# Attention of a transformer block on one core: where a head's value products and output rows run on TensorE, and when the next head's row maxima are taken

### Which function is being tuned?

```
def attend(q_nope, q_rope, k_nope, k_rope, v):
    s = einsum('bqhd,bkhd->bhqk', q_nope, k_nope) + einsum('bqhr,bkr->bhqk', q_rope, k_rope)
    p = softmax(s.astype(float32) * MLA_SCALE, axis=-1).astype(v.dtype)
    return einsum('bhqk,bkhd->bqhd', p, v)
```

### Which lines change?

Four things change together.

- In `todo` the eight `scores` of the next head stand at items 0, 2, 5, 7, 9, 11, 13, 15 (before: 0, 2, 5, 8, 10, 13, 16, 18), and `max_rows(h+1, 0)` ahead of item 10 (before 12). The five `weigh` of half 1 are then no longer parted by `scores`.
- `output_rows(h, 0)` moves from item 8 to item 15, behind the last `scores` and ahead of `weigh` of half 1; `output_rows(h-1, 1)` moves from the head's beginning to behind `project_k`.
- The result of `output_rows` goes to bank R0, which the transposed maxima use too, with waits both ways; `weigh` waits for `values_out` in place of `output`.
- VectorE and ScalarE follow. VectorE: `output(h-1, 1)` moves behind maximum 0; maxima 2 and 3, then `max_rows(h+1, 0)`, `q_lo(h+1)`, maxima 4 to 7, and `output(h, 0)` last. ScalarE: `sums_inverse(h-1, 1)` moves behind exponential 9, `sums_inverse(h, 0)` behind the last.

```
 sums_inverse (ScalarE):
-    act.activation(inv[0:VH, :], PS[VH:P, O0, :], ACT.Ln).then_inc(s_ls, 1)
+    act.activation(inv[0:VH, :], PS[VH:P, R0, :], ACT.Ln).then_inc(s_ls, 1)
 body (ScalarE):
     mixer_rstd(h)
-    if not (isinstance(h, int) and h == 0):
-        sums_inverse(h - 1, 1)
     exps(h, 0, 4)
...
     exps(h, 4, NT)
+    if not (isinstance(h, int) and h == 0):
+        sums_inverse(h - 1, 1)
     if more:
         head_v(h + 1, 1 - j)
-    exps(h, NT, NT + 3)
+    exps(h, NT, NST)
     sums_inverse(h, 0)
-    exps(h, NT + 3, NST)
 output (VectorE):
-    dve.tensor_tensor(dst, PS[0:VH, O0, :], inv[0:VH, :], ALU.mult).then_inc(s_o, 1)
+    dve.tensor_tensor(dst, PS[0:VH, R0, :], inv[0:VH, :], ALU.mult).then_inc(s_o, 1)
 body (VectorE):
-    if not first:
-        output(h - 1, 1 - j, 1)
     max_rows(h, j, 1)
     mixer_gate(h)
     if more:
         k_lo(h + 1, 1 - j)
-        maxima(h + 1, 0, 2)
+        maxima(h + 1, 0, 1)
+    if not first:
+        output(h - 1, 1 - j, 1)
+    if more:
+        maxima(h + 1, 1, 2)
     values_out(h, 0)
     if more:
         maxima(h + 1, 2, 4)
+        max_rows(h + 1, 1 - j, 0)
+        q_lo(h + 1, 1 - j)
+        maxima(h + 1, 4, NQ)
     output(h, j, 0)
-    if more:
-        maxima(h + 1, 4, 5)
-        q_lo(h + 1, 1 - j)
-        maxima(h + 1, 5, 6)
-        max_rows(h + 1, 1 - j, 0)
-        maxima(h + 1, 6, NQ)
 max_rows (TensorE):
+    if not (isinstance(h, int) and h == 0):
+        pe.wait_ge(s_o, 2 * h + (half - 1))
 weigh (TensorE), i == 0:
-    pe.wait_ge(s_o, 2 * h + (half + 1))
+    if half == 1 or not (isinstance(h, int) and h == 0):
+        pe.wait_ge(s_ov, 2 * h + half)
 output_rows (TensorE):
+    pe.wait_ge(s_nr, 2 * h + (2 if last else 3 + half))
+    pe.wait_ge(s_o, 2 * h + (half + 1))
...
-    pe.matmul(PS[0:VH, O0, :], pair_i[:, :], oT[:, :], start=True, stop=True)
-    mm = pe.matmul(PS[VH:P, O0, :], ones[:, :], acc[half][:, :], start=True, stop=True)
+    pe.matmul(PS[0:VH, R0, :], pair_i[:, :], oT[:, :], start=True, stop=True)
+    mm = pe.matmul(PS[VH:P, R0, :], ones[:, :], acc[half][:, :], start=True, stop=True)
 body (TensorE):
     max_rows(h, 1)
-    if not (isinstance(h, int) and h == 0):
-        output_rows(h - 1, 1)
     for n in range(4):
         key_scores(h, j, n)
     if more:
         project_k(h + 1, 1 - j)
+    if not (isinstance(h, int) and h == 0):
+        output_rows(h - 1, 1)
...
-    slot = {0: 0, 2: 1, 5: 2, 8: 3, 10: 4, 13: 5, 16: 6, 18: 7}
+    slot = {0: 0, 2: 1, 5: 2, 7: 3, 9: 4, 11: 5, 13: 6, 15: 7}
     for n, (half, which) in enumerate(todo):
-        if n == 8:
-            output_rows(h, 0)
         if more and n in slot:
             scores(h + 1, 1 - j, slot[n])
-        if more and n == 12:
+        if more and n == 10:
             max_rows(h + 1, 0)
+        if n == 15:
+            output_rows(h, 0, not more)
...
-output_rows(HEADS - 1, 1)
+output_rows(HEADS - 1, 1, True)
```

More of the change, by code:

```diff
@@ L1413, in weigh, with output_rows @@
                         mm.then_inc(s_pv, 1)
-                def output_rows(h, half):
+                def output_rows(h, half, last=False):
+                    pe.wait_ge(s_nr, 2 * h + (2 if last else 3 + half))
+                    pe.wait_ge(s_o, 2 * h + (half + 1))
                     pe.wait_ge(s_ov, 2 * h + (half + 1))
                     pe.wait_ge(s_acc, 18 * h + (9 * half + 9))
-                    pe.matmul(PS[0:VH, O0, :], pair_i[:, :], oT[:, :], start=True, stop=True)
-                    mm = pe.matmul(PS[VH:P, O0, :], ones[:, :], acc[half][:, :], start=True, stop=True)
+                    pe.matmul(PS[0:VH, R0, :], pair_i[:, :], oT[:, :], start=True, stop=True)
+                    mm = pe.matmul(PS[VH:P, R0, :], ones[:, :], acc[half][:, :], start=True, stop=True)
                     mm.then_inc(s_ot, 1)
```

### Where does the old version spend its time?

How to read it: one execution, slowest core, us unless ns; L and a number is a source line. 1 busy time by engine, 2 the same in 40 slices (tenths; PEclk the granted TensorE clock), 3 DMA queues, 4 the chain that set the end, 5 groups by cost and what they waited for, 6 DMA issues and landing times.

```text
span 2477.0 us, 34693 instructions
## 1 busy us (share of the span) xinstructions
PE 2359.8 (95%) x12126; PEld 1657.5 (67%) x12126; DVE 1583.2 (64%) x1915; ACT 1078.9 (44%) x1384; POOL 528.2 (21%) x494
## 2 busy tenths in 40 slices
PE   5999988999989869999999999999999999999996
PEld 3997674555547646676675778778668668668774
DVE  3232766677747667786786876555555555549998
ACT  3332333444443245564564554333323323337775
POOL 0000041656575021121121111110110110102123
PEclk8999999999999979999999999999999999999998
DMA  8450031000013467897987987889987977979996
GB/s 296 154 197 2 27 97 72 8 4 7 15 41 123 155 235 251 299 319 247 308 308 246 327 281 270 299 295 343 353 277 284 351 246 293 343 245 386 382 387 217
DMA packets 241283, 556.80 MB, mean 225 GB/s; under 512 B 27793, under 2 KB 32306, under 8 KB 240082
## 3 DMA queue, kind: packets, MB, share of 16 engines
q1 hardware_dynamic: 225536, 509.10, 57.4%
q0 software_dynamic: 12832, 46.27, 7.1%
q10 hardware_dynamic: 2834, 0.36, 0.1%
HBM read 519.92 MB, written 35.36 MB: 224 GB/s over the span
## 4 chain that ended last, share of the span: by engine, by line
PE 57%; DMA 2%; DVE 1%; issue 1%; ACT 1%; POOL 1%; DVEq 0%; ACTq 0%; POOLq 0%
PE PS L2290 29%; PE PS L2304 14%; PE PS L2285 6%; PE PS L2299 3%; DMA acc_dram<-y,idxs 2%; PE PS L2261 1%; PE PS L2250 1%; PE PS L2275 1%; ACT wh L2433 1%; DVE wl L2549 1%; POOL var L2234 0%; PE PS L2271 0%; DVE hid L2567 0%; DVE y L2612 0%; ACT hid L2445 0%
## 5 line engine op out<-in xcount | busy, mean ns | idle before, releaser
L2549 DVE TENSOR_TENSOR wl<-w,wh 128x2048 fp32r<-128x2048 f32 x312 | 713.5, 2289 | 242.7 <-ACT wh L2433 241.6
L2433 ACT ACTIVATE wh<-w 128x2048 fp32r<-128x2048 f32 x312 | 597.6, 1916 | 409.0 <-PE PS L2290 301.9
L2290 PE MATMUL PS<-wh,xTh 128*128 128x512 f32 x1088 | 352.9, 406 | 0.0
L2290 PE MATMUL PS<-wl,xTh 128*128 128x512 f32 x1088 | 336.6, 391 | 0.0
L2290 PE MATMUL PS<-wh,xTl 128*128 128x512 f32 x1088 | 336.1, 390 | 0.0
L2181 POOL COPY idxg<-tokens 128x1 int32 (+1 forms) x47 | 32.1, 701 | 1059.9 <-PE PS L2250 985.2
L2290 PEld LDWEIGHTS PS<-wh,xTh 128*128 128x128 f32 x1088 | 200.9, 189 | 63.0 <-issue 21.1
L2290 PEld LDWEIGHTS PS<-wl,xTh 128*128 128x128 f32 x1088 | 204.8, 188 | 44.0
L2290 PEld LDWEIGHTS PS<-wh,xTl 128*128 128x128 f32 x1088 | 204.8, 188 | 43.5
L2285 PE MATMUL PS<-w,xTr 128*64 128x512 f32 (+1 forms) x1088 | 181.0, 519 | 0.0
L2304 PE MATMUL PS<-wh,hTh 128*128 128x512 f32 x544 | 178.3, 409 | 1.8 <-DVE hTl L2542 1.8
(11 more groups left out here) (442 smaller groups left out, 3478.0 us busy)
## 6 DMA issues: line engine op xcount, KB each, us to landing
w<-in_w_gu_dram SPq DMA_DIRECT2D x544, 512.0 KB, 11.3
w<-in_w_down_dram SPq DMA_DIRECT2D x136, 1024.0 KB, 12.4
later_wmod<-in_w_mod_dram SPq DMA_DIRECT2D x8, 2048.0 KB, 8.1
wmod<-in_w_mod_dram SPq DMA_DIRECT2D x8, 1024.0 KB, 14.2
x<-in_x_dram SPq DMA_DIRECT2D x8, 512.0 KB, 7.6
rowm<-rowm_dram SPq DMA_DIRECT2D x16, 256.0 KB, 3.3
w_out<-in_w_out_dram SPq DMA_DIRECT2D x1, 4096.0 KB, 12.8
ox<-in_x_dram SPq DMA_DIRECT2D x8, 512.0 KB, 4.1
```

The source lines that it names most:

```text
L2290: mm = pe.matmul(PS[:, b[g], :], x[part.n][:, k, :], ws[s][:, kk, g, :], start=False, stop=end and x is xTl)
L2433: act.activation(wh[c % SLOTS][:, :], w[c][:, :], ACT.Copy).then_inc(s_hi, 1)
L2549: dve.tensor_tensor(wl[c % SLOTS][:, :], w[c][:, :], wh[c % SLOTS][:, :].bitcast(F32), ALU.subtract).then_inc(s_lo, 1)
```

### What were the times without the change?

| | us |
|---|---|
| time, median of 3 runs | 2475.81 (2473.62 to 2480.71) |
| the profiled execution | 2479.17 |
| its span | 2477.0 |
| TensorE matmul busy | 2359.8 (95%), 12126 instructions |
| VectorE busy | 1583.2 (64%) |
| ScalarE busy | 1078.9 (44%) |
| GpSimd busy | 528.2 (21%) |

### What happened to the run time?

New time over old: 1.0139, so slower.

The changed kernel takes 2511.35 us (median; 2509.73 to 2519.17, 6 runs) against 2476.66 for the kernel before on the same chips (6 runs): a ratio of 1.0139, 95% interval 1.0127 to 1.0151. It is 35 us slower. The forecast was 2513, with 2495 to 2530 as its range.

The account below looks back on a forecast made before the run. The prediction took TensorE's instruction order to bound the attention (busy 39.54 of 40 us). +25.6 us from order and waits plus +11 from clock falls made +36.6 on the median 2475.8: 2512.4, say 2513 us, range 2495 to 2530.

Parts of the forecast that it names:

- The stays: TensorE's spells of half-width products: four of eight go in heads 1 to 6; 28 x 0.37 = 10.4 us saved.
- (a) The front: Head's start to project_k: it waits for q_rope, delayed by GpSimd's first add, starting at +9.58 us; before, +9.47.
- (b): From project_k to scores 2: the k_lo wait of 0.43 goes, output_rows adds 0.86; scores 2 at +23.27 us.
- (c) The loop: scores 2 to 7, two items apart: four of five steps take 2.45 us, 0.38 of it idle.
- (d) The long wait: scores 4 to 5: max_rows and q_lo precede maximum 4 on VectorE; step of 5.36 us, 3.2 idle.
- (e) The end: From scores 7 to the next project_q: 6.1 us, with no wait for maximum 7.
- Without the clock: Attention's sum before any clock fall: heads 1 to 6 +25.0, head 0 +3.6, head 7 -3.0, together +25.6 us.
- (f) The clock: Behind the long wait the clock falls in 7 of 10 heads, 2.3 us each: +11 us over seven heads.
- The last head: Head 7, its end set by GpSimd's adds, which start earlier: -3.0 us, range 0 to -4.
- Rival 1: Clock stays up in nearly all heads: +25.6 us, 2501 in all; chance 0.22.
- rival 2: Clock falls in every head and for longer: +25.6 + 7 x 3, 2522 us or more; chance 0.12.
- Rival 3: Faster: the scores loop has slack and the saved stays count, -10.4 - 3.0, 2462 us; chance 0.04.

Follow-up runs that it names:

- front alone: Kernel before, with output_rows of half 1 behind project_k and in R0, ScalarE's and VectorE's work on it moved along: 2479.44 us, ratio 1.0003.
- the add held back: front alone, plus GpSimd's first add of each half 0 waiting until q_rope is over: 2472.73 us, ratio 0.9986 to the kernel before.
- the gap filled: Changed kernel plus eleven full-width products, never read, in the long wait ahead of scores 5: 2506.25 us, ratio 1.0109 to the kernel before.
- the last kernel: Changed kernel with five key sets before project_k, GpSimd's first add held back, last mixer_gate operation, scores, max_rows and q_lo re-placed: 2464.86 us, 0.995 of before.

### Why was the prediction right?

The runs can be stacked: each step differs from the next by one main part. For heads 1 to 6, per head: front alone 40.72 - 40.10 = +0.62; `output_rows` of half 0 joined with `weigh` 40.43 - 40.72 = -0.29 (-0.37 without head 6, which waited 0.4 for `output`); slots two apart with two more stays gone (and `q_lo` later), 41.34 - 40.43 = +0.91; `max_rows` and `q_lo` ahead of maximum 4, 44.06 - 41.34 = +2.72; the clock 45.55 - 44.06 = +1.49. The sum is 5.45. Six heads of it are 32.7 us, head 0 adds 4.25, the last head gives 2.4 back, and 0.8 us of the difference arose before the attention's first head: 35.3.

- *The stays (10.4 us saved).* The price of 0.37 was right. It counts only where TensorE has no wait behind it; the removed one in the front became a wait.
- *(a) The front.* `project_k` at +9.57 for +9.58, idle 1.24, and the lengthened operation with 1.51 for the 1.6 expected, all from reading head 0 of the kernel before, which already had the new order there. That the collision with GpSimd's add is the cause was an argument then; the run with the add held back shows it. The Trainium skill's rule (SBUF — State Buffer, Who interferes with whom), that a VectorE instruction with two inputs in SBUF contends with a GpSimd instruction that reads SBUF, agrees, also for `mixer_gate`'s two large operations: 0.69 became 1.54 and 1.58, while `k_lo`, with one input in PSUM, kept its 0.82. The prediction's own counterexample was thin: in head 0 before, the `q_rope` operation with one input in PSUM had only its last 0.2 us beside the add.
- *(b)* `scores` 2 at +23.07 for +23.27; no wait for `k_lo`, as said.
- *(c) The loop.* 2.43 to 2.45 for `scores` 2 to 3 and 3 to 4 in every head, as read. The two steps behind the long wait took 2.45 to 3.79 at the lower clock; with the gap filled they too take 2.42 to 2.45. That is also why `scores` waited for `negmax` 22 times and not five times a head: with the gap filled it is 35 times.
- *(d) The long wait.* 5.16 for the 5.36 of the sum, 2.8 idle for 3.2: the 1.40 for `q_lo` was too long, start to start it takes 1.23 here, and the idle time is counted from a modelled end.
- *(e) The end.* 6.08 from `scores` 7 to `project_q` with the gap filled, for 6.1 (head 3).
- *Without the clock* the forecast was +25.6; the run with the gap filled gives 6 x 3.96 + 3.24 - 2.0 = +25.0 in the attention.
- *(f) The clock.* +11 was forecast, 10.0 measured, and the nearness is luck, two errors against each other: it fell in seven heads of seven, not in 7 of 10, and each fall cost 1.4 us on average, not 2.3. The price for a given length was about right: 2.0 to 2.2 us where the low level lasted 6.8 (2.4 said), 0.6 to 1.1 where it lasted 3.4 (1.1 said). The mix of lengths was wrong, 3.4 in four heads of seven and never longer than 6.8. The chance of 7 in 10 stood on three idle times. The trace of the kernel before has more: from 50 us on, ten idle times of TensorE over 1.5 us that begin at the full clock. At seven the clock fell, during them or up to 1.0 us behind; at those of 1.59, 2.29 and 3.43 us it did not.
- *The last head* gave 2.4 for 3.0. GpSimd's 18 adds set its end; TensorE waited 4.6 for them there.

Rival 1, the clock up in nearly all heads, would have been 2501; the gap filled is what it describes, and that run gave 2506 as a whole and +25 in the heads. Of rival 2 one half came true, a fall in every head, and not the other, a longer one. Rival 3 is refuted for this order, but its thought, that the loop has room if the slots are spread, is what the last kernel uses.

### What carries over to other kernels?

Where one set of banks makes a loop of product, reduction, product, write down the loop's length first, and keep every other operation of the reducing engine off the step between a finished product and its reduction; two small operations placed there cost 2.7 us a head here. An engine's order is a queue: an operation that waits for another engine holds back everything behind it, here a maximum whose product had been ready for 0.79 us when the queue moved on. Removing work from the bounding engine brings nothing where it then arrives at a wait; look first whether other heads or iterations of the same trace already run in the new order.

### What did the runs show of the hardware that was not expected?

- A stretch of idle time on TensorE of 2.7 to 2.8 us was followed by the 1.2 GHz level in seven cases of seven. Of those of 1.5 to 1.6 at `k_lo` one in four was, in each of two kernels. One of 3.43 in the kernel before was not the earlier trace rows, nor was one of 2.29 at 233. The length of an idle time alone doesn't decide it.
- The level went back up after 3.4 us in four cases and after 6.8 in three, with TensorE busy throughout but for 0.3 us in one of them.
- Filling 2.6 of the 2.8 us with products that nobody reads made the seven heads 10 us shorter.
- GpSimd's adds lengthened VectorE's operations on two SBUF operands from 0.69 to 1.5 us where the add was already under way. One that had begun 0.22 us ahead of an add, in the run with the add held back (556.32 and 556.54), kept its 0.69. A start of GpSimd 1.2 us later made each head 0.9 us shorter.
